# A hybrid decoder block on eight cores: the scores' bias moved from TensorE to VectorE, with the steps around it re-timed

### What does this kernel compute?

```python
proj = h @ w_in[l] + b_in[l]
q, k, v, u, gate_a, gate_s = jnp.split(proj, splits, axis=-1)
attn = _sliding_window_attention(q, k, v, attn_sinks[l], bias)
...
    scores = jnp.einsum('bnqhgd,bnkhd->bnhgqk', q, kk).astype(jnp.float32)
    scores = scores * (HEAD_DIM ** -0.5) + bias
    scores = jnp.where(valid[None, :, None, None], scores, NEG_INF)
    m = jnp.maximum(jnp.max(scores, axis=-1), sink)
    p = jnp.exp(scores - m[..., None])
    denom = jnp.sum(p, axis=-1) + jnp.exp(sink - m)
    p = (p / denom[..., None]).astype(vv.dtype)
    o = jnp.einsum('bnhgqk,bnkhd->bnqhgd', p, vv)
...
y_attn = attn @ w_attn_proj[l]
y = _s5_ssm(u, lambda_re[l], lambda_im[l], log_step[l], ...)   # complex diagonal scan over the sequence
z = jax.nn.gelu(y)
z = z * jax.nn.sigmoid(z @ w_glu[l] + b_glu[l])
y_ssm = z @ w_ssm_proj[l]
merged = jax.nn.sigmoid(gate_a) * y_attn + jax.nn.sigmoid(gate_s) * y_ssm
x = x + g1[:, None, :] * (merged @ w_out[l])
h2 = _modulate(_rmsnorm(x, norm2_g[l]), sh2, sc2)
ff = jnp.square(jax.nn.relu(h2 @ w_ff1[l])) @ w_ff2[l]
x = x + g2[:, None, :] * ff
return _rmsnorm(x, final_g)
```

### What does the change do?

- Scores: the matmul that adds the bias (identity times biasm) is gone. VectorE adds biasm to the bank in place, ahead of the maximum.
- The transposes of a step come two steps after its scores, before one; the product with v three, before two. pr, dgt and st have three buffers each, before two.
- UNIT_C steps are 3, 7, ..., 31, before 3, 5, ..., 17; GLU steps are 34 to 41, before 20 to 27. Its weights are loaded at T == 7.
- Stage A of pass 1 comes after q groups m = 0 and 1, before m = 2 and 3; pass 0 keeps m = 1 and 2. The q groups use banks 0, 5 and 6 in turn.
- For pass 1 the clearing and filling of kz and vT by VectorE moves from the end of pass 0 to around `final(0, 1, range(16))`.
- Setup: the FIR evictions go between the levels of `geometric`; the levels of the first walk's C work (`wc`) and of its tree are spread otherwise; ScalarE scales 9 of 16 chunks, before 8; the queue of weight loads waits for `par` after its first load.

```diff
+QBANKS = [(0, 5, 6)[n % 3] for n in range(16)]
+PROJ = ([(2 * n + g) % 4 for n in range(8) for g in range(2)] + [n % 5 for n in range(18)] + QBANKS + [n % 5 for n in range(16)] + QBANKS)
...
-UNIT_C = {3 + 2 * n: (n // 2, 1 - n % 2) for n in range(8)}
-GLU = {20 + n: (n // 2, n % 2) for n in range(8)}
+UNIT_C = {3 + 4 * n: (n // 2, 1 - n % 2) for n in range(8)}
+GLU = {34 + n: (n // 2, n % 2) for n in range(8)}
...
             if n == 0:
                 g.dma_start(out=Cb[:].rearrange("p a b -> p (a b)"), in_=dram["cb"]).then_inc(cb_in.sem, cb_in.up(0, 16))
+                g.wait_ge(par_in.sem, par_in.at(0))
...
-                    if 1 + p <= m < 3 + p:
-                        c = (m - 1 - p) * 2 + hf
+                    if 1 - p <= m < 3 - p:
+                        c = (m - 1 + p) * 2 + hf
...
-                    t.matmul(pb[b][:], lhsT=q[p][:, hp_, nb * 128:(nb + 1) * 128], rhs=kz[:, hp_ // 4, :, nb * 128:nb * 128 + 256],
-                             start=True, stop=False)
-                    mm = t.matmul(pb[b][:], lhsT=identb[:], rhs=biasm[:, hp_, :, :].rearrange("p a b -> p (a b)"), start=False, stop=not first)
+                    mm = t.matmul(pb[b][:], lhsT=q[p][:, hp_, nb * 128:(nb + 1) * 128], rhs=kz[:, hp_ // 4, :, nb * 128:nb * 128 + 256],
+                                  start=True, stop=not first)
...
-                if 1 <= s_ < 65:
-                    sj = s_ - 1
+                if 2 <= s_ < 66:
+                    sj = s_ - 2
...
-                if s_ >= 2:
-                    sj = s_ - 2
+                if s_ >= 3:
+                    sj = s_ - 3
...
-            for kc in range(8):
+            for kc in range(9):
...
-        def geometric():
+        def geometric(between):
...
+                if between:
+                    fir_out_of(*between.pop(0))
...
             if n == 3:
-                wc(3)
-                wc(4)
+                wc(2)
...
             elif n == 2:
                 wc(0)
                 wc(1)
-                wc(2)
             elif n == 4:
+                wc(3)
+            elif n == 5:
                 tree_level(0, 1)
-            elif n == 5:
+                wc(4)
+            else:
                 wc(5)
                 wc(6)
-            else:
-                wc(7)
-                tree_level(0, 2)
...
-        for s_ in range(3, 7):
+        wc(7)
+        for s_ in range(2, 7):
...
+                v.wait_ge(a_h.sem, a_h.at((1, 3, 15)))
                 diag(("f", 0, 1), 4, rt[1], dgm)
+                kept(v.memset(kz[64:128, :, 0, :], 0.0))
+                kept(v.memset(kz[0:64, :, 1, :], 0.0))
                 final(0, 1, range(16))
+                after()
+                kept(v.tensor_copy(out=kz[0:64, :, 0, 0:128], in_=kprev[0:64, :, :]))
...
-                    kept(v.reduce_max(out=st[i][:, 6:8], in_=pb[2 + i][:].rearrange("p (e n) -> p e n", e=2), axis=mybir.AxisListType.X))
+                    kept(tt(bs[:], bs[:], biasm[:, hp_, :, :].rearrange("p a b -> p (a b)"), A))
+                    after()
+                    kept(v.reduce_max(out=st[i][:, 6:8], in_=bs[:].rearrange("p (e n) -> p e n", e=2), axis=mybir.AxisListType.X))
```

More of the change, by code:

```diff
@@ L47 @@
 }
-PROJ = ([(2 * n + g) % 4 for n in range(8) for g in range(2)] + [n % 5 for n in range(18)]
-        + [0, 1, 2, 3, 4, 0, 1, 2, 3, 4, 0, 1, 2, 3, 4, 0]
-        + [n % 5 for n in range(16)] + [0, 1, 2, 3, 4, 0, 1, 2, 3, 4, 0, 1, 2, 3, 4, 0])
+QBANKS = [(0, 5, 6)[n % 3] for n in range(16)]
+PROJ = ([(2 * n + g) % 4 for n in range(8) for g in range(2)] + [n % 5 for n in range(18)] + QBANKS + [n % 5 for n in range(16)] + QBANKS)
 WO = ([(m, hf) for hf in range(2) for m in range(6)] + [(6, 0), (7, 0), (6, 1), (7, 1)]
@@ L205, in emit @@
     lin = Line(T0 + 22016, T0 + 31744)
-    pr = [lin("pr%d" % i, [128, 2, 256], BF16) for i in range(2)]
+    pr = [lin("pr%d" % i, [128, 2, 256], BF16) for i in range(3)]
     pT = [lin("pT%d" % i, [128, 2, 2, 128], BF16) for i in range(2)]
-    dgt = [lin("dgt%d" % i, [128, 2, 128], BF16) for i in range(2)]
-    st = [lin("st%d" % i, [128, 12], F32) for i in range(2)]
+    dgt = [lin("dgt%d" % i, [128, 2, 128], BF16) for i in range(3)]
+    st = [lin("st%d" % i, [128, 12], F32) for i in range(3)]
     lin = Line(T0 + 16384, T0 + 22016)
@@ L453, in pool @@
                 load(("g", p, T), dram["w_ga" if T < 8 else "w_gs"][T % 8], mm_g, (p, 4 * T + 3))
-                if T == 4:
+                if T == 7:
                     load(("glu", p), dram["w_glu"], mm_glu, (p, 3, 1), ring_g)
@@ L769, in pe @@
             t.wait_ge(bm_in.sem, bm_in.at(p))
-            for s_ in range(66):
+            for s_ in range(67):
                 if s_ < 64:
@@ L804, in pe @@
                     i = tile(("glu", p))
-                    if s_ == 20:
+                    if s_ == 34:
                         t.wait_ge(d_zg.sem, d_zg.at((p, 3, 0)))
@@ L827, in pe @@
                             lo = (jk * 2 + e2) * 128
-                            mm = t.matmul(pb[4][:, lo:lo + 128], lhsT=pr[sj % 2][:, e2, jk * 128:(jk + 1) * 128], rhs=dgt[sj % 2][:, e2, :],
+                            mm = t.matmul(pb[4][:, lo:lo + 128], lhsT=pr[sj % 3][:, e2, jk * 128:(jk + 1) * 128], rhs=dgt[sj % 3][:, e2, :],
                                           start=True, stop=True)
                     mm.then_inc(mm_pt.sem, mm_pt.up((p, sj)))
-                if s_ >= 2:
-                    sj = s_ - 2
+                if s_ >= 3:
+                    sj = s_ - 3
                     nb, hp_ = sj // 8, sj % 8
@@ L1164, in act @@
                     i = s_ % 2
+                    i3 = s_ % 3
                     for e2 in range(2):
                         a.wait_ge(d_s.sem, d_s.at((p, s_)))
[L1167 to L1170, removed]
+                        if s_ >= 3:
+                            a.wait_ge(mm_pt.sem, mm_pt.at((p, s_ - 3)))
+                        ins = a.activation(out=pr[i3][:, e2, :], in_=pb[2 + i][:, e2 * 256:(e2 + 1) * 256], func=AF.Exp,
+                                           bias=st[i3][:, e2:e2 + 1], scale=1.0, accum_out=st[i3][:, 2 + e2:3 + e2])
                     ins.then_inc(a_p.sem, a_p.up((p, s_)))
                     a.wait_ge(d_e.sem, d_e.at((p, s_)))
-                    a.activation(out=st[i][:, 10:12], in_=st[i][:, 8:10], func=AF.Exp).then_inc(a_es.sem, a_es.up((p, s_)))
+                    a.activation(out=st[i3][:, 10:12], in_=st[i3][:, 8:10], func=AF.Exp).then_inc(a_es.sem, a_es.up((p, s_)))
                 if s_ in UNIT_C:
                     c, jh = UNIT_C[s_]
-                    i = ((s_ - 3) // 2) % 2
+                    i = ((s_ - 3) // 4) % 2
                     a.wait_ge(d_y.sem, d_y.at((p, c, jh)))
@@ L1180, in act @@
                     c, jh = UNIT_C[s_ - 1]
-                    i = ((s_ - 4) // 2) % 2
+                    i = ((s_ - 4) // 4) % 2
                     a.wait_ge(d_yc.sem, d_yc.at((p, c, jh)))
@@ L1194, in act @@
                         a_g.sem, a_g.up((p, s_)))
-                if s_ >= 3 and s_ % 2 == 1:
-                    sj = s_ - 2
+                if s_ >= 4 and s_ % 2 == 0:
+                    sj = s_ - 3
                     nb, hp_ = sj // 8, sj % 8 - 1
@@ L1475, in geometric, with fir_out_of @@
                 after()
-        powers()
[L1478 to L1483, removed]
+                if between:
+                    fir_out_of(*between.pop(0))
+        def fir_out_of(c, hh):
+            v.wait_ge(mm_setup.sem, mm_setup.at(("FIR", c, hh)))
+            tt(FIRb[:, c, 4 * hh:4 * hh + 4, :], pb[2 + hh][:].rearrange("p (d n) -> p d n", d=4),
+               p_("bdmask").unsqueeze(1).to_broadcast([128, 4, 128]), M).then_inc(d_setup.sem, d_setup.up(("FIR", c, hh)))
+        powers()
+        geometric([(c, hh) for c in range(4) for hh in range(2)])
         make_mod(1, 5)
@@ L1659, in scale_half @@
                 v.wait_ge(mm_p.sem, mm_p.at(("pre", n - 2, 1)))
-            tt(hp[n % 2][:, 8:16, :], xst[n % 2][:, 8:16, :], gm1[:, 8:16].unsqueeze(2).to_broadcast([128, 8, 256]), M).then_inc(
+            tt(hp[n % 2][:, 9:16, :], xst[n % 2][:, 9:16, :], gm1[:, 9:16].unsqueeze(2).to_broadcast([128, 7, 256]), M).then_inc(
                 d_xg.sem, d_xg.up(n))
@@ L1820, in dve @@
                 v.wait_ge(a_rt.sem, a_rt.at(("f", 0, 1)))
+                v.wait_ge(a_h.sem, a_h.at((1, 3, 15)))
                 diag(("f", 0, 1), 4, rt[1], dgm)
+                kept(v.memset(kz[64:128, :, 0, :], 0.0))
+                kept(v.memset(kz[0:64, :, 1, :], 0.0))
                 final(0, 1, range(16))
+                after()
+                kept(v.tensor_copy(out=kz[0:64, :, 0, 0:128], in_=kprev[0:64, :, :]))
+                kept(v.tensor_copy(out=kz[64:128, :, 1, 0:128], in_=kprev[64:128, :, :]))
+                v.tensor_copy(out=vT[:, 0, :], in_=vprev[:]).then_inc(d_kz.sem, d_kz.up(1))
                 nd += 8
@@ L1834, in dve @@
             scan(p)
-            for s_ in range(66):
```

(22 more changed lines are left out.)

### What did one profiled run look like?

How to read it: one execution, slowest core, us unless ns; L and a number is a source line. 1 busy time by engine, 2 the same in 40 slices (tenths; PEclk the granted TensorE clock), 3 DMA queues, 4 the chain that set the end, 5 groups by cost and what they waited for, 6 DMA issues and landing times.

```text
span 3420.6 us, 50104 instructions; the slowest of 8 cores (3410.2 to 3420.6 us)
## 1 busy us (share of the span) xinstructions
PE 3198.6 (94%) x17740; PEld 1530.7 (45%) x17740; DVE 1479.2 (43%) x3187; ACT 849.3 (25%) x1912; POOL 149.5 (4%) x268
## 2 busy tenths in 40 slices
PE   2567999999999999999999989999999999999997
PEld 1444444444444444444444444544444444444443
DVE  6676676556342212222147276557342222222225
ACT  2435145540141011110133135540241010010111
POOL 1000000000000000000000000000000000000000
PEclk9877999999999999999999999999999999999998
DMA  9972647879775445445456823436355444444443
GB/s 191 221 209 79 120 94 118 143 152 184 121 134 100 74 74 113 89 93 113 74 124 144 202 56 50 75 76 137 73 90 80 76 74 74 78 80 77 75 74 99
DMA packets 47903, 368.58 MB, mean 108 GB/s; under 512 B 5296, under 2 KB 5296, under 8 KB 10032
## 3 DMA queue, kind: packets, MB, share of 16 engines
q0 software_dynamic: 37584, 267.67, 46.8%
q1 hardware_dynamic: 10080, 97.72, 8.5%
HBM read 608.89 MB, written 24.12 MB: 185 GB/s over the span
## 4 chain that ended last, share of the span: by engine, by line
PE 86%; DVE 7%; DMA 2%; issue 2%; ACT 2%; DVEq 0%; ACTq 0%; SPq 0%; POOLq 0%
PE pb L875 55%; PE pb L817 13%; PE pb L551 4%; PE pb L861 3%; PE pb L865 2%; DMA ring_a<-w_ada 2%; DVE Z L1278 1%; DMA xst<-xp 1%; DVE xr L1286 1%; PE pb L776 1%; PE pb L828 1%; PE pb L569 1%; PE pb L839 1%; DVE P L1278 1%; PE pb L778 1%
## 5 line engine op out<-in xcount | busy, mean ns | idle before, releaser
L875 PE MATMUL pb<-hh,ring 128*128 128x512 bf16 x4096 | 889.3, 379 | 6.0 <-ACT hh L1216 6.0
L875 PE MATMUL pb<-hid,ring 128*128 128x512 bf16 x4096 | 887.3, 379 | 0.0
L875 PEld LDWEIGHTS pb<-hh,ring 128*128 128x128 bf16 x4096 | 400.3, 98 | 492.7 <-issue 13.6
L875 PEld LDWEIGHTS pb<-hid,ring 128*128 128x128 bf16 x4096 | 400.8, 98 | 482.2 <-issue 1.1
L1286 DVE SCALAR_TENSOR_TENSOR xr<-pb,mod,xr 128x512 f32<-128x512 f32 x320 | 240.1, 750 | 731.0 <-PE pb L875 729.3
L1278 DVE TENSOR_TENSOR hid<-rl 128x512 bf16<-128x512 f32 x256 | 177.2, 692 | 696.3 <-ACT rl L1237 696.1
L817 PE MATMUL pb<-h,ring 128*128 128x512 bf16 x2048 | 464.5, 380 | 0.0
L1237 ACT ACTIVATE rl<-pb 128x512 f32<-128x512 f32 x256 | 152.7, 596 | 1180.4 <-PE pb L875 1180.4
L817 PEld LDWEIGHTS pb<-h,ring 128*128 128x128 bf16 x2048 | 199.4, 98 | 241.0 <-issue 2.5
L875 PE MATMUL pb<-mg,ring 128*128 128x512 bf16 x1024 | 222.8, 379 | 1.1 <-DVE sqm L1286 1.1
L551 PE MATMUL pb<-h,ring 128*128 128x512 bf16 x896 | 202.3, 387 | 17.1 <-DVE h L1283 7.5
(11 more groups left out here) (293 smaller groups left out, 2370.2 us busy)
## 6 DMA issues: line engine op xcount, KB each, us to landing
ring<-w POOLq DMA_DIRECT2D x128, 1024.0 KB, 9.0
ring_a<-w_ada POOLq DMA_DIRECT2D x48, 1024.0 KB, 11.6
xst<-xp SPq DMA_DIRECT2D x8, 2048.0 KB, 17.9
ring<-w_ga POOLq DMA_DIRECT2D x16, 1024.0 KB, 9.3
ring<-w_gs POOLq DMA_DIRECT2D x16, 1024.0 KB, 10.4
xr<-x SPq DMA_DIRECT2D x8, 2048.0 KB, 15.9
ring<-w_o POOLq DMA_DIRECT2D x16, 1024.0 KB, 11.9
xs<-x SPq DMA_DIRECT2D x16, 1024.0 KB, 5.1
```

The costliest lines, as they stand in the source:

```text
L875: mm = t.matmul(pb[b][:], lhsT=ring[i][:, kc, mc * 128:(mc + 1) * 128], rhs=src[:, kc, cols], start=kc == 0, stop=kc == 15)
```

### How long did it take before?

| | us |
|---|---|
| median of 3 runs | 3419.09 |
| fastest | 3418.09 |
| profiled execution | 3422.16, span 3420.6 |
| TensorE busy | 3198.6 (94%) |
| VectorE busy | 1479.2 (43%) |
| ScalarE busy | 849.3 (25%) |
| VectorE busy, 2100 to 2200 us (loop of pass 1) | 58.44 |
| TensorE busy, the same 100 us | 99.88 |

### What was expected?

VectorE's serial chain, 4.87 us a step against TensorE's 4.12, was taken to bound the attention. From 3419 us, +15 in each of two passes and 8 off before the attention gave 3441, rounded to 3440; range 3402 to 3462.

### What happened to the run time?

New time over old: 1.0139, so slower.

The changed kernel takes 1.0139 of the time of the kernel before, 95% interval [1.0121, 1.0157]: the fastest runs are 3464.80 and 3417.78 us, 47 us apart. Before the change the same core had 3411.1 us; the page before and the earlier trace rows are of core 2, then the slowest, with 3420.6 us.

A forecast was written before the change was run, and what follows sets the result against it.

The forecast's parts named there:

- The main cause: Attention steps: the bias addition lengthens VectorE's serial chain to 4.87 us, over TensorE's new 4.12, so VectorE becomes the limit.
- 28 us off if TensorE stays the limit: Attention loops: removing 128 bias matmuls of 0.217 us gives 28 us if TensorE stays the limit, which was not expected.
- The transposes' delay is buffering and can't repay a lag: Attention loops: delaying the transposes by a step only buffers, so it can't repay VectorE's lag; no size given.
- Stage A at the first q tile takes away the stall of pass 1: Start of pass 1: scan ends about 14 us earlier, removing the 9.1 us stall; counted within that pass's +15 us.
- the size of a pass: Attention loop: 64 x 4.87 + 13 = 325 us a pass, making each pass 15 us longer, pass 1's stall gain counted.
- The step chain: VectorE, reduce to reduce in attention: 4.09 us with half a cast (0.23), plus addition 0.69 and 0.09 to the reduce: 4.87.
- The state-space units: Attention loops: sixteen state-space steps add about 0.2 us each to VectorE's chain, part of the 13 us a pass.
- the gated-linear steps: Attention loops: eight gated-linear steps add about 1.25 us each to VectorE's chain, part of the 13 us a pass.
- 8 us off before the attention: Before attention: waits for row scales (32.4 us) and scaled input (13.3 us) shrink as work moves behind them; 8 us off.

### Why the prediction had the mechanism and missed the size

The forecast was 3440 us, 3402 to 3462, against a measured 3465.84 us. The direction was right, the size too small by half: +21 us forecast, about +47 measured.

**The main cause, as forecast.** In the attention loops the addition of the bias lengthens VectorE's serial chain of a step beyond TensorE's work for it, and VectorE becomes the limit. One of the 64 steps of a pass goes: addition, maximum, minus maximum, ScalarE's exponentials, sum, reciprocal, diagonals, gate, every second time a cast. Where nothing else is interleaved it took 4.94 us on average after the change (4.65 without the cast, 5.23 with it), and TensorE has 4.12 us of work. Before, TensorE had 4.33 us and was the limit. With the bias matmul put back and everything else of the change kept, the fastest run was 3402.74 us, 62 us below the changed kernel; with the addition alone put into the kernel before, 3479.56 us, 63 us above the 3416.54 us of that kernel measured beside it. With neither addition nor matmul it was 3382.62 us. VectorE was busy for 58.9 of 90 us in a stretch of the changed loop (2240 to 2330 us), and the chain of work that ended last had no piece of TensorE in it there: a chain, not a busy engine, was the limit. The Trainium skill's page "VectorE: DVE Perf Modes", section "Rules for kernel authors", advises for chained operations to minimise their number, not the semaphores. On the number of operations the runs agree: one taken out of every second step (the cast, to ScalarE) gave 30.5 us back. ScalarE, for whose copy TensorE was seen waiting, got more work by it, so ScalarE was not the limit.

**"28 us off if TensorE stays the limit": rightly set aside.** The missing matmul is 128 times 0.217 us of TensorE's work, and the forecast did not expect it to show in the time. With the re-timed steps and the bias on TensorE the loops took 321.0 and 301.8 us, and with no bias work at all 308.8 and 291.4, so without an addition the matmul would have been worth 22.6 us of the 28. In the plain steps of pass 1 the scores came 4.11 us apart instead of 4.33, the full gain, with VectorE's chain at 4.14 just keeping up. In the eight gated-linear steps nothing was gained (eight of them took 41.8 and then 42.0 us), as VectorE's reduces come mostly 5.01 and 5.57 us apart there in either kernel. The addition takes away all of it and more.

**"The transposes' delay is buffering and can't repay a lag": right.** The forecast said that later transposes and third buffers don't help once VectorE is the limit. With the addition in both, the loop of pass 0 took 342.2 us with transposes one step late and two buffers, and 344.8 us with two steps and three.

**"Stage A at the first q tile takes away the stall of pass 1": right.** With the bias on TensorE and all else changed, the loop of pass 1 fell from 311.6 to 301.8 us. In the changed kernel the longest wait for the diagonals is 3.7 us where it was 9.1, and from the first scores to the first reduce it took 1.4 us, before 12.3. This gain is inside the +26.2 us of that loop.

**The step that failed first: the size of a pass, put at +15 us and measured at +26.** The step chain was put at 4.87 us and came to 4.94, mostly because a cast was taken at the 0.46 us by which it delays the next reduce. It costs 0.58: in the changed kernel the addition starts 0.60 us after the gate's eviction without a cast and 1.18 us with one, because without it the addition overlaps the end of the eviction by 0.08 us, and behind it and ahead of it nothing overlaps. The trace of before shows the same two distances, from the gate to the reduce: 2205.14 to 2205.74 us without a cast and 2200.70 to 2201.88 with one, on core 2, so this price could have been read before the run.

The state-space units add 0.66 us each (eight of them, 5.3 us a pass; 3.2 were put down), the gated-linear steps 1.15 us each, where 1.25 was put down. From the first reduce to the last it was 328.8 and 327.8 us. By the forecast's own terms, 63 intervals of 4.87 and 13 us, it should have been 320; with the measured terms it is 326, and the last 2 to 3 us are single intervals that are some tenths longer. The ends were too short as well: from the last reduce to the merge it took 8.7 us (7.1 to 7.2 before; 8.1 and 8.3 with the bias on TensorE, where the transposes also come a step later), and 7.7 were left for it; and in pass 0 it took 7.4 us from the first scores to the first reduce, where the 5.8 of before were kept. In pass 0 these are 8.8, 0.9 and 1.6 us, the missing 11. In pass 1 the stretch from the first reduce to the merge was put at 327.5 us and took 336.5.

**The second step that failed: 8 us off before the attention.** The mean of the eight cores is 2.3 us off (434.7 us up to the first scores, then 432.4), and core 4 has +0.3; the cores of the kernel before lie between 431.2 and 436.8. The waits did shrink where the change put work away from them: on core 4 TensorE's first wait for the scaled input fell from 13.9 to 5.5 us and the walk began 3.3 us sooner. But the fourth piece of x came by DMA no sooner (156.4 us before, 159.6 after). This is VectorE's wait for it before the change, and then after:

```profile
156.44 2.29 DVE L1278 TENSOR_TENSOR hp<-xst,gm 128x2048 bf16<-128x2048 f32 x1 [15.07 <-DMA xst<-xp]
```

```profile
159.64 2.03 DVE L1278 TENSOR_TENSOR hp<-xst,gm 128x1792 bf16<-128x1792 f32 x1 [23.55 <-DMA xst<-xp]
```

And the C and tree work that was moved behind the last rows stood ahead of their scales, so the last wait for them grew, on every core (8.2 to 9.8 us before, 18.7 after); on core 4 before, then after:

```profile
253.11 0.76 PE L540 MATMUL pb<-dgx,ones_f 128*128 128x256 f32 x1 [9.79 <-DVE dgx L1278]
```

```profile
258.08 1.19 PE L540 MATMUL pb<-dgx,ones_f 128*128 128x256 f32 x2 [18.68 <-DVE dgx L1278]
```

On core 4 the projections that follow began 6.1 us later (304.4 against 298.3), and took 5.8 us less up to the first scores (433.5 against 433.2). What of the change shortened them was not tried apart. The kernel with the addition alone has the setup and the projections of before, and reached the first scores at 432.8 us in the mean of its cores; the changed kernel with the bias matmul put back has the new ones, and took 433.2. So the moves ahead of the attention gave nothing that stands out from the spread of the cores.

**What the sum left out: 4.0 us less between the loops** (mean of the eight cores, 1230.8 to 1226.8), for which the forecast had no term. With the addition alone this stretch took 1232.0 us, with the bias matmul put back 1223.9. Which of the moves there gives it was not tried apart.

**The range** ended 4 us under the result. Both passes are the same 63 intervals, so their errors add up and don't offset each other: each 0.1 us of error in an interval is 13 us in the kernel.

### What carries over to other kernels?

Before an operation is moved to an engine that looks 60% busy, follow one step of that engine from an operation to the same one in the next step, with its waits for other engines inside, and put the new operation into that loop; if the sum exceeds the limiting engine's step, that engine becomes the limit, and later consumers and more buffers didn't help here. Price each operation by the distance between the starts of its neighbours with and without it (0.58 us for a cast that is busy for 0.43). Where a second engine's step is close behind the limiting one's (here 4.14 us against 4.33), removing work from the first is worth at most the gap, and it differs from step to step: the full 0.22 us in plain steps here, nothing in the gated-linear ones. A wait named for an engine (here for ScalarE's copy, 32.0 us) can be the far end of another engine's chain: give that engine more work and see whether the time rises.

### What did the runs show of the hardware?

- On VectorE an operation of 0.69 us costs 0.80 when the next one waits for its result (addition at 2230.61, reduce at 2231.41), and 0.60 when the next is independent (gate at 2230.01, addition at 2230.61). All 128 additions of the changed kernel are 0.79 or 0.80 us ahead of their reduce; before the change the same reduce came 0.60 us behind the gate, whose result it doesn't use. The Trainium skill's page "VectorE: DVE Perf Modes", section "The DRAIN you can't avoid", says of eight copies that a semaphore after each costs nothing extra over one at the end. Here an operation that waits for the one ahead starts 0.2 us later than one that does not, and for this kernel the measurement decides.
- The cast that works on partitions 64 to 127 overlaps neither neighbour, which work on all 128: the gate's eviction ends at 2235.34, it starts at 2235.38 and ends at 2235.81, and the addition starts at 2235.84. The same page of the Trainium skill, in the section "Two Vector instructions with no wait between them", has an instruction held until all earlier ones are finished when its input or output starts in another quadrant (32 partitions) than the last one in the same memory did. The trace agrees for the cast and for the addition behind it; whether the cast on other partitions would overlap was not tried.
